# Three pairs of expert rows brought to their tokens by one-hot products on TensorE, beside rows that pass through HBM

**Profile.** The page is one execution under the profiler, slowest core; times in us unless marked ns, Lnnn a source line. Parts: engine busy times, 40 slices in busy tenths (PEclk is TensorE's granted clock), DMA queues, the critical chain, the costliest instruction groups (busy, mean ns, idle before and its releaser), DMA issues.

```text
span 1089.5 us, 20788 instructions
## 1 busy us (share of the span) xinstructions
PE 1060.6 (97%) x8464; PEld 917.4 (84%) x8464; DVE 688.6 (63%) x1304; ACT 521.7 (48%) x915; POOL 101.5 (9%) x169
## 2 busy tenths in 40 slices
PE   8999999999999999999999999999999999999994
PEld 6888999999999888889999999998899755555552
DVE  5685788888855667598888975778555621111114
ACT  4544666656544545485666554575463211111113
POOL 5010000000000000010000003000100022221210
PEclk9999999999999999999999999999998999999998
DMA  9664575777645455467687555744249699999994
GB/s 275 218 222 161 158 232 157 210 219 228 200 161 183 155 184 183 137 195 209 185 243 213 178 174 175 211 155 117 78 157 421 253 413 417 414 416 415 414 409 172
DMA packets 201919, 253.76 MB, mean 233 GB/s; under 512 B 21968, under 2 KB 181265, under 8 KB 189537
## 3 DMA queue, kind: packets, MB, share of 16 engines
q1 hardware_dynamic: 187406, 223.65, 60.5%
q0 software_dynamic: 14000, 28.63, 7.7%
q10 hardware_dynamic: 419, 0.16, 0.1%
HBM read 274.39 MB, written 11.55 MB: 262 GB/s over the span
## 4 chain that ended last, share of the span: by engine, by line
PE 84%; DVE 6%; ACT 4%; issue 2%; SPq 2%; DMA 2%; DVEq 0%; ACTq 0%; POOLq 0%
PE ps L925 18%; PE ps L926 17%; PE ps L927 17%; PE ps L3100 13%; PE ps L3113 6%; DVE wlo L879 1%; PE ps L818 1%; ACT whi L859 1%; PE ps L2664 1%; SPq L1071 1%; PE ps L3088 1%; DMA yl<-spread 1%; ACT xhi L884 1%; PE ps L3143 1%; PE ps L3045 1%
## 5 line engine op out<-in xcount | busy, mean ns | idle before, releaser
L925 PE MATMUL ps<-xhi,whi 128*128 128x272 f32 (+2 forms) x1312 | 386.1, 294 | 7.4 <-DVE xlo L894 3.0
L926 PE MATMUL ps<-xlo,whi 128*128 128x272 f32 (+2 forms) x1312 | 375.2, 286 | 0.0
L927 PE MATMUL ps<-xhi,wlo 128*128 128x272 f32 (+2 forms) x1312 | 374.1, 285 | 0.0
L879 DVE TENSOR_TENSOR wlo<-raw,whi 128x2048 fp32r<-128x2048 f32 (+1 forms) x112 | 252.1, 2253 | 96.1 <-ACT whi L859 95.8
L859 ACT ACTIVATE whi<-raw 128x2048 fp32r<-128x2048 f32 (+1 forms) x112 | 210.8, 1883 | 174.9 <-PE ps L927 174.5
L925 PEld LDWEIGHTS ps<-xhi,whi 128*128 128x128 f32 x1312 | 247.1, 188 | 16.4 <-issue 12.4
L926 PEld LDWEIGHTS ps<-xlo,whi 128*128 128x128 f32 x1312 | 247.1, 188 | 1.1 <-issue 0.5
L927 PEld LDWEIGHTS ps<-xhi,wlo 128*128 128x128 f32 x1312 | 246.9, 188 | 0.0
L925 PE MATMUL ps<-hhi,whi 128*128 128x272 f32 (+2 forms) x384 | 110.5, 288 | 0.0
L926 PE MATMUL ps<-hlo,whi 128*128 128x272 f32 (+2 forms) x384 | 109.3, 285 | 0.0
L927 PE MATMUL ps<-hhi,wlo 128*128 128x272 f32 (+2 forms) x384 | 109.0, 284 | 0.0
(11 more groups left out here) (527 smaller groups left out, 1772.4 us busy)
## 6 DMA issues: line engine op xcount, KB each, us to landing
raw<-in_w_up SPq DMA_DIRECT2D x88, 512.0 KB, 5.2
raw<-in_w_in SPq DMA_DIRECT2D x32, 1024.0 KB, 5.5
ada<-in_w_ada POOLq DMA_DIRECT2D x48, 512.0 KB, 5.2
raw<-in_w_down SPq DMA_DIRECT2D x16, 896.0 KB, 4.6
raw<-in_w_exp_gate SPq DMA_DIRECT2D x10, 1024.0 KB, 12.8
raw<-in_w_exp_up SPq DMA_DIRECT2D x10, 1024.0 KB, 16.2
raw<-in_w_exp_down SPq DMA_DIRECT2D x10, 1024.0 KB, 12.3
raw<-in_w_out SPq DMA_DIRECT2D x8, 1024.0 KB, 4.9
```

The lines of the kernel that those rows point to most:

```text
L879: dve.tensor_tensor(wlo[SLOT[n]][:, 0:nk, :], raw[n % RAW][:, 0:nk, :], whi[SLOT[n]][:, 0:nk, :].bitcast(F32), ALU.subtract).then_inc(s_w_ ...
L925: pe.matmul(dst, ah, bh, start=first, stop=False, **kw)
L926: pe.matmul(dst, ah, bl, start=False, stop=False, **kw)
L927: return pe.matmul(dst, al, bh, start=False, stop=last, **kw)
```

**Starting point.**

| what | value |
|---|---|
| median of 3 runs | 1091.56 us (1090.29 to 1092.31) |
| profiled execution: span from first to last instruction | 1089.5 us (its own device time is not listed beside the three) |
| mean granted TensorE clock, as a share of full speed | 0.991 |
| TensorE busy | 1060.6 us, 97% of the span |
| VectorE, ScalarE, GpSimd busy | 688.6, 521.7, 101.5 us |
| software DMA queue (the scatters and gathers among it) | 28.63 MB, 7.7% of 16 engines' span |
| share of TensorE in the chain that ended last | 84% |

**Task.**

```python
def hierarchical_moe(h, w_rg, b_rg, w_re, b_re, w_gate, w_up, w_down):
    ...                                        # group, then top 2 of its 8 experts
    weights = (g_w * e_w).astype(h.dtype)      # 256 tokens x 2
    expert = (g_idx * EXPERTS_PER_GROUP + e_idx).reshape(-1)   # 32 experts
    order = jnp.argsort(expert)
    inv = jnp.argsort(order)
    xs = tok[order // TOP_K]                   # 512 rows
    hg = lax.ragged_dot(xs, w_gate, sizes)
    hu = lax.ragged_dot(xs, w_up, sizes)
    ys = lax.ragged_dot(jax.nn.silu(hg) * hu, w_down, sizes)
    ys = ys[inv].reshape(N, TOP_K, D)
    out = jnp.einsum('nkd,nk->nd', ys, weights)
    return out.reshape(B, T, D)

        # in second_block:
        y = hierarchical_moe(h, ...)
        x = x + ga2 * rmsnorm(y, ln2_post[l])
```

**Modification.** Overflow pair 3 and pairs 14 and 15 reach the tokens through gated one-hot matrices (`over_rows`, `prior_rows`, `last_rows`); zeros are scattered to all three pairs' rows of `spread` at the start of the stage, and their own scatters are gone. SyncE's loads of `yl` wait for the scatters up to pair 13. The loaded rows, weighed and added in `yl[:, t, 1, :]`, are multiplied by the identity into the same PSUM banks as the one-hot products, and the norm and the gain read those banks. The square of the norm is taken in two halves of 512 columns; the bias of the logarithm carries the first half's sum. The weighing of the first 128 tokens moves from ScalarE to VectorE.

```diff
-LAST_BANK = [(1, 2), (0, 3)]
+SUM_BANK = [(0, 3), (4, 5)]
+AHEAD = (NPAIR - 2, NPAIR - 1)
...
                 sp.dma_start(ebuf[u], expert_rows(kind)[P * e:P * e + P, :]).then_inc(ebuf_sem[u], 16)
-            sp.wait_ge(s_scat[0], 16 * (len(Y_ORDER) // 2))
-            sp.wait_ge(s_scat[1], 16 * (len(Y_ORDER) // 2))
+            sp.wait_ge(s_scat[0], 16 * (len(Y_ORDER) // 2 - 1))
+            sp.wait_ge(s_scat[1], 16 * (len(Y_ORDER) // 2 + 1))
...
-            pool.indirect_dma_start(out=spread[0:SLOTS, :], out_offset=bass.IndirectOffsetOnAxis(ap=dest[:, NPAIR - 1:NPAIR], axis=0),
-                                    in_=Yb[:, 1, :], in_offset=None, bounds_check=SLOTS - 1,
-                                    oob_is_err=False).then_inc(s_scat[1], 16)
+            for p in AHEAD + (OVERS[-1][0] // 2,):
+                if p >= NPAIR:
+                    pool.wait_ge(s_dest.sem, s_dest.after(1))
+                pool.indirect_dma_start(out=spread[0:SLOTS, :], out_offset=bass.IndirectOffsetOnAxis(ap=dest[:, p:p + 1], axis=0),
+                                        in_=Yb[:, 1, :], in_offset=None, bounds_check=SLOTS - 1,
+                                        oob_is_err=False).then_inc(s_scat[1], 16)
             for p in range(NPAIR):
-                if p >= 1:
+                if 1 <= p < NPAIR - 1:
                     return_rows(PAIRS[p - 1])
                 f, q, kind = phase_at(p)
                 if phase_at(p + 2)[0] is not None:
@@ -1241,9 +1248,7 @@
                 if p == NPAIR - 1:
                     pool.wait_ge(s_w_used.sem, s_w_used.after(("gb", 0, OVERS[-1][1]), 0))
                     pool.dma_start(gain[:, :], spread[SLOTS + ROW_GAIN2:SLOTS + ROW_GAIN2 + 1, :].broadcast_to([P, D])).then_inc(s_gains, 16)
-                if kind == "dn":
-                    if q == 0:
-                        pool.wait_ge(s_dest.sem, s_dest.after(1))
+                if kind == "dn" and q < len(OVERS) - 1:
                     return_rows(OVERS[q])
...
-                if y:
-                    act.wait_ge(s_scat[y % 2], 16 * (y // 2 + y % 2))
+                if y == len(Y_ORDER) - 1:
+                    act.wait_ge(s_resid.sem, s_resid.after("over rows"))
+                elif y:
+                    act.wait_ge(s_scat[y % 2], 16 * (y // 2 + 3 * (y % 2)))
                 act.activation(Yb[:, y % 2, 0:512], ps[4 + 2 * (y % 2)][:, :], ACT.Copy).then_inc(s_y_left.sem, s_y_left.event(y))
...
+            act.wait_ge(s_yl[1], 32)
+            act.activation(yl[:, 1, 0, :], yl[:, 1, 0, :], ACT.Copy, scale=rt[:, 1, 107:108]).then_inc(s_tail_act.sem, s_tail_act.event("tail_a", 1))
             for t in range(2):
-                act.wait_ge(s_yl[t], 32)
-                act.wait_ge(s_tail_dve.sem, s_tail_dve.after("gates"))
-                act.activation(yl[:, t, 0, :], yl[:, t, 0, :], ACT.Copy, scale=rt[:, t, 107:108]).then_inc(s_tail_act.sem, s_tail_act.event("tail_a", t))
-            for t in range(2):
-                act.wait_ge(s_tail_dve.sem, s_tail_dve.after("tail_z", t, 1))
-                if t:
-                    act.wait_ge(s_tail_act.sem, s_tail_act.after("tail_sq", 0))
-                act.activation(junk[:, :], yl[:, t, 1, :], ACT.Square, accum_out=ss[:, t:t + 1]).then_inc(s_tail_act.sem, s_tail_act.event("tail_sq", t))
-                act.wait_ge(s_tail_act.sem, s_tail_act.after("tail_sq", t))
-                act.activation(ss[:, t:t + 1], ss[:, t:t + 1], ACT.Ln, bias=epst[:, 0:1], scale=1.0 / D).then_inc(s_tail_act.sem, s_tail_act.event("tail_ln", t))
+                act.wait_ge(s_resid.sem, s_resid.after("last", t, 0))
+                act.activation(junk[:, 0:512], ps[SUM_BANK[t][0]][:, :], ACT.Square, accum_out=ss[:, 4 * t:4 * t + 1]).then_inc(s_tail_act.sem, s_tail_act.event("tail_sq", t, 0))
+                act.wait_ge(s_tail_act.sem, s_tail_act.after("tail_sq", t, 0))
+                act.activation(ss[:, 4 * t + 2:4 * t + 3], ss[:, 4 * t:4 * t + 1], ACT.Identity, bias=epst[:, 0:1], scale=1.0 / D).then_inc(s_tail_act.sem, s_tail_act.event("tail_eps", t))
+                act.wait_ge(s_tail_dve.sem, s_tail_dve.after("tail_g", t, 1))
+                act.activation(junk[:, 512:1024], ps[SUM_BANK[t][1]][:, :], ACT.Square, accum_out=ss[:, 4 * t + 1:4 * t + 2]).then_inc(s_tail_act.sem, s_tail_act.event("tail_sq", t, 1))
+                act.wait_ge(s_tail_act.sem, s_tail_act.after("tail_sq", t, 1))
+                act.activation(ss[:, 4 * t + 1:4 * t + 2], ss[:, 4 * t + 1:4 * t + 2], ACT.Ln, bias=ss[:, 4 * t + 2:4 * t + 3], scale=1.0 / D).then_inc(s_tail_act.sem, s_tail_act.event("tail_ln", t))
                 act.wait_ge(s_tail_act.sem, s_tail_act.after("tail_ln", t))
-                act.activation(ss[:, t:t + 1], ss[:, t:t + 1], ACT.Exp, scale=-0.5).then_inc(s_tail_act.sem, s_tail_act.event("tail_rt", t))
+                act.activation(ss[:, 4 * t + 3:4 * t + 4], ss[:, 4 * t + 1:4 * t + 2], ACT.Exp, scale=-0.5).then_inc(s_tail_act.sem, s_tail_act.event("tail_rt", t))
...
                 f, q, kind = phase_at(p)
+                if p == NPAIR:
+                    dve.wait_ge(s_yl[0], 32)
+                    dve.tensor_scalar(yl[:, 0, 0, :], yl[:, 0, 0, :], R(0, 107, 108), None, ALU.mult).then_inc(s_tail_dve.sem, s_tail_dve.event("tail_a", 0))
+                    sum_rows(0)
                 if p >= 1:
                     y_right(PAIRS[p - 1])
...
-                    r(dve.tensor_scalar(last_rows[:, :], iota[:, :], 1.0, inv[:, NPAIR - 1:NPAIR], ALU.add, ALU.is_equal))
+                    r(dve.tensor_scalar(matched[:, 0:2], inv[:, AHEAD[0]:AHEAD[1] + 1], -1.0, None, ALU.add))
...
-                    r(dve.tensor_tensor(last_rows[:, :], last_rows[:, :], ps[3][:, :], ALU.mult))
-                    dve.tensor_tensor(last_rows[:, 0:T2], last_rows[:, 0:T2], last_rows[:, T2:2 * T2], ALU.add).then_inc(s_tail_dve.sem, s_tail_dve.event("last_rows"))
+                    r(dve.tensor_scalar(matched[:, 2:3], inv[:, OVERS[-1][0] // 2:OVERS[-1][0] // 2 + 1], -1.0, None, ALU.add))
+                    for n, first in ((1, last_rows), (0, prior_rows), (2, over_rows)):
+                        dve.scalar_tensor_tensor(first[:, 0:T2], iota[:, 0:T2], matched[:, n:n + 1], ps[3][:, 0:T2], ALU.is_equal, ALU.mult)
+                        r(dve.scalar_tensor_tensor(last_rows[:, T2:2 * T2], iota[:, T2:2 * T2], matched[:, n:n + 1], ps[3][:, T2:2 * T2], ALU.is_equal, ALU.mult))
+                        r(dve.tensor_tensor(first[:, 0:T2], first[:, 0:T2], last_rows[:, T2:2 * T2], ALU.add))
+                    dve.memset(ss[:, :], 0.0).then_inc(s_tail_dve.sem, s_tail_dve.event("last_rows"))
...
-            def add_last(t):
-
-                dve.wait_ge(s_tail_dve.sem, s_tail_dve.after("tail_y", t))
-                for h in range(2):
-                    dve.wait_ge(s_resid.sem, s_resid.after("last", t, h))
-                    cs = slice(512 * h, 512 * h + 512)
-                    dve.tensor_tensor(yl[:, t, 1, cs], ps[LAST_BANK[t][h]][:, :], yl[:, t, 1, cs], ALU.add).then_inc(s_tail_dve.sem, s_tail_dve.event("tail_z", t, h))
-
-            def by_weight(t):
-
-                dve.wait_ge(s_tail_dve.sem, s_tail_dve.after("tail_z", t, 1))
-                for h in range(2):
-                    cs = slice(512 * h, 512 * h + 512)
-                    dve.tensor_tensor(yl[:, t, 0, cs], yl[:, t, 1, cs], gain[:, cs], ALU.mult).then_inc(s_tail_dve.sem, s_tail_dve.event("tail_g", t, h))
+            def by_weight(t, h):
+
+                dve.wait_ge(s_resid.sem, s_resid.after("last", t, h))
+                if h == 0:
+                    dve.wait_ge(s_tail_act.sem, s_tail_act.after("tail_sq", t, 0))
+                cs = slice(512 * h, 512 * h + 512)
+                dve.tensor_tensor(yl[:, t, 0, cs], ps[SUM_BANK[t][h]][:, :], gain[:, cs], ALU.mult).then_inc(s_tail_dve.sem, s_tail_dve.event("tail_g", t, h))
 
             def close(t):
 
@@ -2605,16 +2618,15 @@
                 for h in range(2):
                     dve.wait_ge(s_tail_dve.sem, s_tail_dve.after("tail_g", t, h))
                     cs = slice(512 * h, 512 * h + 512)
-                    dve.scalar_tensor_tensor(yl[:, t, 1, cs], yl[:, t, 0, cs], ss[:, t:t + 1], Xtok[:, t, cs], ALU.mult, ALU.add).then_inc(s_tail_dve.sem, s_tail_dve.event("done", t, h))
-
+                    dve.scalar_tensor_tensor(yl[:, t, 1, cs], yl[:, t, 0, cs], ss[:, 4 * t + 3:4 * t + 4], Xtok[:, t, cs], ALU.mult, ALU.add).then_inc(s_tail_dve.sem, s_tail_dve.event("done", t, h))
+
+            sum_rows(1)
             dve.wait_ge(s_gains, 96)
-            sum_rows(0)
-            add_last(0)
-            sum_rows(1)
-            add_last(1)
-            by_weight(0)
+            by_weight(0, 1)
+            by_weight(0, 0)
             close(0)
-            by_weight(1)
+            by_weight(1, 1)
+            by_weight(1, 0)
             close(1)
...
+            def over_pair(t):
+
+                for h in range(2):
```

(70 more changed lines are left out.)

**Estimate beforehand.** Expert products bind until about 1070 us, then yl's loads; changed, TensorE's products do. Down-projection to 1079.1, products 7.1 and closing 3.2 us reach 1089.4 against 1087.1, 2.3 us more: 1093.8 us, range 1091.4 to 1095.8.

**Effect.** Run time stayed within half a per cent, up by 0.22%.

| | before | changed |
|---|---|---|
| median of 17 runs each | 1091.01 us (1088.83 to 1093.65) | 1093.42 us (1091.52 to 1096.72) |
| ratio to before, 95% interval | | 1.0022 (1.0014 to 1.0031) |
| profiled execution: span | 1089.5 us | 1089.8 us (its own time 1091.52 us) |
| TensorE busy | 1060.6 us | 1069.6 us |
| mean granted clock | 0.991 | 0.995 |

The account below looks back on a forecast made before the run.

Parts of the forecast that it names:

- The chances: Whole kernel: faster by over 0.2% 0.12, within 0.2% 0.38, slower by over 0.2% 0.50.
- The price of one product: TensorE's 128x512 products: four took 3.7 us before, so one costs 0.86 to 0.93 us.
- The eight early products: Ahead of the last pair's down-projection: they add 1.6, 0.9 and 3.1 us, so it ends 5.6 us later, near 1079.1.
- The loaded rows in time: End of kernel: yl is in place before the last pair's rows, so the wait for its loads disappears.
- all sixteen stand in its order on the way to the end: TensorE: sixteen products instead of four, eight ahead of the last down-projection, eight behind it taking 7.1 us to 1086.2.
- what the stretch behind them would save: Behind the down-projection: 7.1 us of products and 3.2 us of closing, from 1079.1 to 1089.4; before, 1073.5 to 1087.1.
- under the expert stage: Loads of yl start two scatters earlier, during the expert products; no cost to the weights was counted.
- The early work that was counted as free: Early in the stage: VectorE's additional one-hot work and two extra scatters of zeros lie in slack, counted as nothing.
- The other side: Ahead of the down-projection: the eight early products hide more or run denser, costing 2.5 us; kernel ends at 1090.8 us.

Follow-up runs that it names:

- the early loads alone: Kernel before with zeros to three pairs, no scatters of overflow pair 3 and pair 14, yl loads after pair 13's scatter, no new products; 1090.80 us, ratio 0.9990.

**Why the prediction was right, and where one of its steps was not.**

The prediction was that the kernel becomes 2.3 us slower, since TensorE's additional products cost more than the removed wait for the loaded rows is worth. It became slower, by 2.4 us in the medians (1091.01 to 1093.42; ratio 1.0022, 1.0014 to 1.0031) and by 1.95 us between the traces, counted from the last point that both have in common. The chances were less sure of it: one half for more than 0.2% slower, and 0.38 for within 0.2%, and the interval, 0.14 to 0.31%, does not separate these two.

**The main cause is shown.** Eight one-hot products of overflow pair 3 and pair 14 now stand ahead of the last pair's down-projection on TensorE. With these eight left out, and with them only the wait of the last copies for their end, the distance to the end fell by 3.50 us, and the kernel ran at a ratio of 0.9990 to the kernel before, instead of 1.0022. The ledger, each step measured on the chip: the early loads alone gain 1.33 us; with the closing in PSUM beside them it is 1.55 us; the eight products take 3.50 us; the sum is 1.95 us slower. (All are distances from VectorE's gated product of pair 14, the last but one, to the last closing step, in one trace each.)

**The price of one product**, put at 0.86 to 0.93 us, was right: two took 1.72 us.

**The eight early products** were to move the down-projection by 5.6 us, as only 1.6 us of them would hide in waits. It started 4.98 us later, so 1.9 of their 6.9 us were hidden. The two in the gate product of the last pair added 1.57 us to the start of its up product (1.6 expected), the next two 0.64 us more until the last turn (0.9), and the four behind it 2.77 us (3.1). The gaps in front of them were small, and the trace of before had said how small: 0.2, 0.9 and 0.5 us.

**The loaded rows in time** was right: VectorE began on them at 1071.3 us, and the identity products that read their sum could not begin before 1076.8. The stretch behind the down-projection shrank by 3.03 us; 3.3 was expected (10.3 us against 13.6).

**The step that failed: "all sixteen stand in its order on the way to the end."** Only twelve do. Behind the down-projection the path goes through four products, those that complete the first 128 tokens, and then through VectorE and ScalarE, which close these tokens until 1084.0 us; TensorE's last four products run beside that and end at 1083.9. With the last two of them left out the distance changed by +0.22 us, not by -1.7. That the sum came out right in this step was luck: both routes are equally long here, to a tenth of a microsecond. The other two sizes were off in opposite ways and cancelled in part: 0.6 us too much for the early products, and 0.3 us too much for what the stretch behind them would save, so the traces show 1.95 us and not 2.3.

**What the prediction did not have: the last weights come later.** It let the loads run "under the expert stage" for nothing. The last up weights landed 26.9 us after their issue instead of 25.5. GpSimd had been held by two scatters; without them it issues the 512 KB load of `gain` 14 us earlier (counted from pair 14's `hu`), while the DMA engines still work through the weights. With that load and the loads of `yl` the engines stay full for longer: 408 GB/s from 8 to 10 us behind that point, where the kernel before was down to 270. The load of `gain` is the cause: counted from weights that landed before any of these loads were issued, the last ones take 1.2 us longer than in the kernel before with `gain` alone early, 1.3 us with the loads of `yl` early too, and no longer with the loads of `yl` alone early, in one trace each. With both early and no additional products TensorE waited 1.5 us for them, where the kernel before waited 0.2. In the changed kernel this wait is hidden, since the first two early products, 1.72 us, fill almost exactly that time; so the eight cost 3.50 us when they are taken out, and not the 4.98 us by which they moved the down-projection. The Trainium skill, page "DMA: Bandwidth & Descriptors", section "Queues, rings and completion order", says that each DMA engine takes turns between the queues for which it has work. By that rule a load on GpSimd's queue takes its share from weights queued long before on SyncE's, and the traces agree with these 1.2 us.

**The early work that was counted as free** was free: from pair 0 to pair 14 the two traces keep a constant 1.67 us, though two more scatters of zeros, and nine one-hot steps on VectorE where three stood, lie between.

**The other side**, that more of the early products disappears, down to 2.5 us, did not come: 4.98 us.

One rival was that the closing steps set the new time, since ScalarE's square and VectorE's gain product now read the same PSUM banks in turns. These turns are there (the second square of the first tokens waits 0.64 us, that of the second 0.57 us), but leaving out products of TensorE alone gave 3.50 us back. What the turns cost by themselves was not measured. The Trainium skill, page "PSUM — Partial Sum Buffer", section "PSUM bank collisions raise a hardware error", says that two engines must not touch one bank at once, reads included; the kernel's order of these steps follows that, and no run here shows what happens without it.

What stays open: why all weights take up to 0.8 us longer in one of these traces than in another (25.8 and 25.0 us for the same load, which lands ahead of all the loads that were moved). TensorE's wait for weights, and the distance with it, may differ by as much from one execution to the next; in the four traces that the ledger is made of, that load took 25.0 or 25.1 us.

**What to carry to other kernels.**

A product that replaces a trip through HBM is free only where its engine idles, so count the gaps in front of the place where it goes: 6.9 us of early products found 1.9 us of them here. When three items take the new way, price each alone: returning one of them, the overflow pair, through HBM took 3.48 us off the distance (which also put the load of `gain` behind a scatter again), while its loads, issued 6.4 us later, still arrived 0.5 us sooner. And when a wait is taken from an engine that issues transfers, look at what it issues next, which may be a load that nobody needs yet and that delays one that is needed now.

**What the runs showed of the hardware.**

Loads issued earlier, while the DMA engines were busy for all of their time with weights, did not arrive earlier: the loads of `yl` took 11.7 us to land in the changed kernel, 6.3 us when they were issued 6.4 us later, and 5.1 us in the kernel before, behind all weights. And 512 KB of another engine's queue, issued some 14 us after the weights, delayed their landing by 1.2 us, counted from weights that landed before, about what 512 KB take at the 415 GB/s that the DMA engines moved from 900 to 1025 us (1.3 us, an estimate). Loads of 2 MB on the weights' own queue, issued behind them but early, did not delay them (0.5 us in both counts).
